# Prompt attention: where the softmax scale is applied, and which operand of the values product is held

**Profiler page.** How to read it: one execution, slowest core, us unless ns; L and a number is a source line. 1 busy time by engine, 2 the same in 40 slices (tenths; PEclk the granted TensorE clock), 3 DMA queues, 4 the chain that set the end, 5 groups by cost and what they waited for, 6 DMA issues and landing times. The chain is left out here.

```text
span 2991.0 us, 60241 instructions
## 1 busy us (share of the span) xinstructions
PE 2811.2 (94%) x24873; PEld 2558.0 (86%) x24873; DVE 1741.4 (58%) x3025; ACT 1077.3 (36%) x2174; POOL 1212.0 (41%) x835
## 2 busy tenths in 40 slices
PE   6999999999999989999999997898989999999996
PEld 4887776666668989999999987877989999999996
DVE  5341245588864876666652276975586666664234
ACT  4511026522225633333320145765553333331111
POOL 2411137733325544444431145784544444433202
PEclk8999989999999999999999998998999999999998
DMA  9555400187743313232382323111232323254422
GB/s 313 185 181 195 137 22 1 52 281 273 278 155 102 118 60 102 103 107 98 102 293 104 126 83 92 43 33 50 83 100 84 109 90 115 89 213 167 148 83 83
DMA packets 232396, 377.87 MB, mean 126 GB/s; under 512 B 14523, under 2 KB 155196, under 8 KB 223669
## 3 DMA queue, kind: packets, MB, share of 16 engines
q1 hardware_dynamic: 200108, 253.95, 25.8%
q0 software_dynamic: 11776, 75.50, 7.2%
q10 hardware_dynamic: 20240, 44.57, 4.1%
HBM read 298.71 MB, written 73.28 MB: 124 GB/s over the span
## 5 line engine op out<-in xcount | busy, mean ns | idle before, releaser
L804 PE MATMUL ps<-HS,w_split 128*128 128x272 f32 x1920 | 272.3, 292 | 23.1 <-POOL w_split L1397 9.8
L804 PEld LDWEIGHTS ps<-HS,w_split 128*128 128x128 f32 x1920 | 253.1, 190 | 28.7 <-ACT sg L1061 14.3
L820 PE MATMUL ps<-HS,w_ring 128*128 128x272 f32 x1920 | 274.7, 290 | 0.0
L820 PEld LDWEIGHTS ps<-HS,w_ring 128*128 128x128 f32 x1920 | 255.4, 190 | 0.0
L2328 PEld LDWEIGHTS ps<-HS_in,w_split 128*128 128x128 f32 x1728 | 223.8, 192 | 28.7 <-issue 18.0
L1799 DVE TENSOR_TENSOR Y<-Y,ps 128x272 f32<-128x272 f32 x256 | 111.9, 437 | 224.9 <-PE ps L820 224.9
L2328 PE MATMUL ps<-HS_in,w_split 128*128 128x272 f32 x1728 | 234.8, 295 | 8.5 <-DVE HS_in L2548 8.4
L1397 POOL TENSOR_TENSOR w_split<-w_raw,w_split 128x512 fp32r<-128x512 f32 x120 | 169.9, 1429 | 156.1 <-ACT w_split L1053 156.1
L775 PE MATMUL ps<-HS,w_ring 128*128 128x272 f32 x1344 | 179.3, 294 | 18.0 <-PEq L3466 11.4
L775 PEld LDWEIGHTS ps<-HS,w_ring 128*128 128x128 f32 x1344 | 175.1, 193 | 20.3 <-POOLq L1446 11.6
L1397 POOL TENSOR_TENSOR w_ring<-w_raw,w_ring 128x512 fp32r<-128x512 f32 x40 | 61.1, 1528 | 270.0 <-ACT w_ring L1053 270.0
(11 more groups left out here) (503 smaller groups left out, 6384.2 us busy)
## 6 DMA issues: line engine op xcount, KB each, us to landing
hid_spill<-hid SPq DMA_DIRECT2D x40, 1088.0 KB, 7.4
w_mod_half<-w_mod_in SPq DMA_DIRECT2D x40, 1024.0 KB, 6.5
HS<-hid_spill ACTq DMA_DIRECT2D x32, 1088.0 KB, 10.7
w_raw<-w_ffn_gate_in SPq DMA_DIRECT2D x44, 512.0 KB, 4.1
w_raw<-w_ffn_up_in SPq DMA_DIRECT2D x44, 512.0 KB, 4.7
w_raw<-w_ffn_down_in SPq DMA_DIRECT2D x44, 512.0 KB, 4.6
x_part<-x_spill SPq DMA_DIRECT2D x54, 272.0 KB, 3.0
x_spill<-Y SPq DMA_DIRECT2D x12, 1088.0 KB, 5.6
```

The lines of the kernel that those rows point to most:

```text
L804: ins = pe.matmul(psum(U.banks(u)[b]), part_slot(j, a)[:, k, :], token_part(n, j, e)[:, k, :], start=(j < 3 and k == 0 and i == 0), stop=( ...
L820: ins = pe.matmul(down_bank(n), slots[DOWN_SLOT[t]][:, a, d * P:(d + 1) * P], hid_cols(k, t, q)[:, e, :], start=(t == lo and j == 0), stop ...
```

**Starting point.**

| what | value |
|---|---|
| time, median of 3 runs | 2984.7 us (2984.61 to 2985.17) |
| the profiled execution's own time | 2993.13 us |
| its span | 2991.0 us |
| TensorE (PE) busy | 2811.2 us, 94% |
| VectorE (DVE) busy | 1741.4 us, 58% |
| ScalarE (ACT) busy | 1077.3 us, 36% |
| GpSimd (POOL) busy | 1212.0 us, 41% |
| mean granted TensorE clock | 0.973 |

**Computes.**

```python
def block(args):
    qlb, qpb, blk = args
    q_pos = blk * Q_BLOCK + jnp.arange(Q_BLOCK)
    sc = jnp.where(key_pos[None, :] <= q_pos[:, None], mla_scores(qlb, qpb, ckv, kpe), NEG_INF)
    p = jax.nn.softmax(sc, axis=-1).astype(ckv.dtype)
    return jnp.einsum('bhst,btr->bhsr', p, ckv)
...
yb = jnp.einsum('bhsr,rhv->bshv', o_lat, w_uv).reshape(b, s, N_HEADS_B * V_DIM)
```

**Modification.** The probabilities stay unscaled, so GpSimd's pass over them is gone. In the values product the turned probabilities are the weights (128 x 128) and the values move (64 columns), so queries are on the output's partitions; the two heads of a pair now write two column halves of one bank, one head after the other. VectorE scales each half by its row's inverse into `o_tok`, TensorE transposes that 128 x 128 tile, and ScalarE copies it to `yb`. The small softmax tiles go from four to eight, and the values product runs one step later.

```diff
--- before.py
+++ after.py
@@ -2740,7 +2740,8 @@
         ka = first.keys[:, :].rearrange("p (h n) -> p h n", h=NH)
         va = tile(nc, cm, "v_all", [P, NQ, NH * VD])
         work = tile(nc, cm, "work", [P, 7 * NPR])
-        st = [tile(nc, cm, f"softmax{u}", [P, 4]) for u in range(4)]
+        st = [tile(nc, cm, f"softmax{u}", [P, 4]) for u in range(8)]
+        o_tok = [tile(nc, cm, f"o_tok{u}", [P, P]) for u in range(2)]
         q_sin = [work[:, u * T:(u + 1) * T] for u in range(2)]
         wq = work[:, 3 * NPR:3 * NPR + 3 * NH * P].rearrange("p (k h n) -> p k h n", k=3, h=NH)
         pr = [work[:, u * NPR:(u + 1) * NPR] for u in range(3)]
@@ -2753,6 +2754,7 @@
         (scored, masked, peaked, biased, exped, inverted, normed, turned, t_copied, valued, v_copied) = sems(
             nc, cm, "scored", "masked", "peaked", "biased", "exped", "inverted", "normed", "turned", "t_copied", "valued",
             "v_copied")
+        o_turned, = sems(nc, cm, "o_turned")
         own_scored, own_step, own_exped = sems(nc, cm, "own_scored", "own_step", "own_exped")
         block = cm.enter_context(nc.Block(no_gpsimd_drain=True))
         sc = [c.ps[:, 2 * u:2 * u + 2, :].rearrange("p a n -> p (a n)") for u in range(2)]
@@ -2853,7 +2855,7 @@
                 ins.then_inc(lat_made, 1)
 
             def turn(u):
-                pe.wait_ge(normed, u + 1)
+                pe.wait_ge(exped, u + 1)
                 for j, (lo, hi) in enumerate(pieces(u)):
                     p = first_piece[u] + j
                     if p < 2:
@@ -2885,26 +2887,32 @@
                 pe.wait_ge(t_copied, first_piece[2 * m + 2])
                 if m >= 2:
                     pe.wait_ge(v_copied, m - 1)
-                for k in range(b + 1):
-                    for e in range(2):
-                        u = 2 * m + e
-                        h = head(u)
-                        ins = pe.matmul(c.ps[64 * e:64 * e + 64, 6 + m % 2, 0:P], va[:, k, h * VD:(h + 1) * VD],
-                                        pt[u % 4][:, k * P:(k + 1) * P], start=(k == 0), stop=(k == b))
+                for e in range(2):
+                    u = 2 * m + e
+                    h = head(u)
+                    for k in range(b + 1):
+                        ins = pe.matmul(c.ps[:, 6 + m % 2, 64 * e:64 * e + 64], pt[u % 4][:, k * P:(k + 1) * P],
+                                        va[:, k, h * VD:(h + 1) * VD], start=(k == 0), stop=(k == b))
                 ins.then_inc(valued, 1)
+
+            def turn_out(m):
+                pe.wait_ge(normed, m + 1)
+                pe.transpose(c.ps[:, 6 + m % 2, P:2 * P], o_tok[m % 2][:, :], c.ident).then_inc(o_turned, 1)
 
             scores(0)
             scores(1)
             latents()
-            for u in range(NU + 2):
+            for u in range(NU + 4):
                 if u + 2 < NU:
                     scores(u + 2)
                 if u == NU - 1:
                     own_scores()
                 if 1 <= u <= NU:
                     turn(u - 1)
-                if u >= 2 and (u - 2) % 2:
-                    values((u - 2) // 2)
+                if u >= 5 and u % 2:
+                    turn_out((u - 5) // 2)
+                if 3 <= u < NU + 2 and u % 2:
+                    values((u - 3) // 2)
 
         @block.scalar
         def _(act):
@@ -2927,8 +2935,8 @@
                     act.wait_ge(q_roped, NH)
                 if u >= 3:
                     act.wait_ge(turned, first_piece[u - 2])
-                act.activation(pr[u % 3][:, 0:n], sc[u % 2][:, 0:n], ACT.Exp, bias=st[u % 4][:, 1:2], scale=SCALE,
-                               accum_out=st[u % 4][:, 2:3]).then_inc(exped, 1)
+                act.activation(pr[u % 3][:, 0:n], sc[u % 2][:, 0:n], ACT.Exp, bias=st[u % 8][:, 1:2], scale=SCALE,
+                               accum_out=st[u % 8][:, 2:3]).then_inc(exped, 1)
 
             def copy_turned(u):
                 if u >= 4:
@@ -2940,10 +2948,10 @@
 
             def copy_values(m):
                 i, b = head(2 * m) // 2, blk(2 * m)
-                act.wait_ge(valued, m + 1)
-                act.activation(yb[:, i, b * P:(b + 1) * P], c.ps[:, 6 + m % 2, 0:P], ACT.Copy).then_inc(v_copied, 1)
-
-            for u in range(NU + 3):
+                act.wait_ge(o_turned, m + 1)
+                act.activation(yb[:, i, b * P:(b + 1) * P], c.ps[:, 6 + m % 2, P:2 * P], ACT.Copy).then_inc(v_copied, 1)
+
+            for u in range(NU + 5):
                 if u < NU:
                     exp(u)
                 if 2 <= u < NU + 2:
@@ -2954,8 +2962,8 @@
                         act.activation(own_p[:, i, :], own[:, i * NSA:(i + 1) * NSA], ACT.Exp,
                                        bias=first.own_b[:, i:i + 1], scale=SCALE, accum_out=first.sums[:, i:i + 1]
                                        ).then_inc(own_exped, 1)
-                if u >= 4 and u % 2 == 0:
-                    copy_values((u - 4) // 2)
+                if u >= 6 and u % 2 == 0:
+                    copy_values((u - 6) // 2)
 
         @block.vector
         def _(dve):
@@ -2988,10 +2996,10 @@
 
                 b = blk(u)
                 n = (b + 1) * P
-                s = st[u % 4]
+                s = st[u % 8]
                 dve.wait_ge(scored, u + 1)
-                if u >= 4:
-                    dve.wait_ge(normed, u - 3)
+                if u >= 8:
+                    dve.wait_ge(normed, (u - 8) // 2 + 1)
                 diag = sc[u % 2][:, b * P:n]
                 dve.tensor_tensor(diag, diag, c.causal, ALU.add).then_inc(masked, 1)
                 dve.wait_ge(masked, u + 1)
@@ -2999,8 +3007,18 @@
                 dve.wait_ge(peaked, u + 1)
                 dve.tensor_scalar(s[:, 1:2], s[:, 0:1], -SCALE, None, ALU.mult).then_inc(biased, 1)
 
+            def normalise(m):
+                dve.wait_ge(valued, m + 1)
+                dve.wait_ge(inverted, 2 * m + 2)
+                if m >= 2:
+                    dve.wait_ge(o_turned, m - 1)
+                for e in range(2):
+                    ins = dve.tensor_scalar(o_tok[m % 2][:, 64 * e:64 * e + 64], c.ps[:, 6 + m % 2, 64 * e:64 * e + 64],
+                                            st[(2 * m + e) % 8][:, 3:4], None, ALU.mult)
+                ins.then_inc(normed, 1)
+
             def invert(u):
-                s = st[u % 4]
+                s = st[u % 8]
                 dve.wait_ge(exped, u + 1)
                 dve.reciprocal(s[:, 3:4], s[:, 2:3]).then_inc(inverted, 1)
 
@@ -3014,16 +3032,21 @@
                 invert(u)
                 if u + 2 < NU:
                     maxes(u + 2)
+                if u >= 4 and u % 2 == 0:
+                    normalise((u - 4) // 2)
             step = Link(dve, own_step)
             dve.wait_ge(own_scored, 1)
             step(dve.tensor_tensor(own, own, c.decmask, ALU.add))
             step(dve.tensor_reduce(first.own_m[:, :], own.rearrange("p (i n) -> p i n", i=NPAIR), AX.X, ALU.max))
             step(dve.tensor_scalar(first.own_b[:, :], first.own_m[:, :], -SCALE, None, ALU.mult))
+            normalise(NP2 - 2)
             dve.wait_ge(scored, NU)
             dve.wait_ge(first.kpe_in, 32)
             for g in range(2):
                 if g == 0:
                     dve.wait_ge(first.units_in[0], PAGES_IN)
+                else:
+                    normalise(NP2 - 1)
                 for e in range(2):
                     ins = first.turn_pages(dve, g, e, first.units[0][e][:, G4 * g:G4 * g + G4, :])
                 ins.then_inc(first.turned, 1)
@@ -3052,11 +3075,6 @@
                 pool.wait_ge(qpe_set, r + 1)
             pool.wait_ge(k_made, NH // 2)
             first.gather_pages(pool, c, first.units[0][1], 0, 1, first.units_in[0])
-            for u in range(NU):
-                n = (blk(u) + 1) * P
-                pool.wait_ge(inverted, u + 1)
-                pool.tensor_scalar(pr[u % 3][:, 0:n], pr[u % 3][:, 0:n], st[u % 4][:, 3:4], None, ALU.mult
-                                   ).then_inc(normed, 1)
             pool.wait_ge(scored, NU)
             for e in range(2):
                 first.gather_pages(pool, c, first.units[1][e], 1, e, first.units_in[1])
```

**Estimate beforehand.** TensorE was taken to bound the stage. Values product 30 us, plus transposes 4, less 6 absorbed and 5 from earlier gathers, gave +23 us: 3008 us forecast, range 2999 to 3018.

**After the run.** New time over old: 1.0093, so slower.

The changed kernel takes 3012.55 us (median of 4 runs, 3012.15 to 3014.98) against 2984.93 us (2984.61 to 2986.16): a ratio of 1.0093, 95% interval 1.008 to 1.0105, or 27.6 us slower. The profiled execution of the changed kernel took 3012.51 us, with a span of 3010.6 us.

A forecast was written before the change was run, and what follows sets the result against it.

The forecast's parts named there:

- TensorE bounds the stage and GpSimd does not: Stage from 441 to 588 us: TensorE busy 141.0 of 147 us, GpSimd 109.2, so removing GpSimd's scaling frees a non-pacing engine.
- 6 us on idle time and stalls of TensorE: In the stage, TensorE's idle time and stalls hidden in busy time at the first blocks absorb perhaps 6 us.
- each record of the product would take 0.107 us in place of 0.055: Values product, 128 weight columns and 64 moving: 0.052 us more for each of 576 records, +30 us.
- strongest way to the other side: Values product still steps at 0.055 us, transposes are absorbed, earlier gathers give 5 to 6 us: 2979 us; chance of faster 0.04.
- the 32 output transposes add 4 us: On TensorE, 32 transposes of outputs at about 0.12 us each add 4 us.
- 5 us come back through earlier gathers: Start of the following stage: gathers no longer behind GpSimd's last 2.85 us scaling; some 5 us of waiting come back.

**Why the prediction was right on the time and wrong on what comes back.**

**The main cause.** The change made TensorE's values product slower, on the engine that was the limit. With the division and the output transposes left out of both, the kernel took 2984.0 us with values as weights (64 columns, two heads side by side) and 3007.5 us with probabilities as weights (128 columns); from the first scores to the end of the attention stages that is 470.6 against 495.4 us. The form alone cost 24.8 us, where the whole change cost 27.1 us.

**That TensorE bounds the stage and GpSimd does not: right.** Taking GpSimd's pass of 109 us away, with the old form of the product and the division left out, gained 5.7 us in that stretch and some 4 us in the time (ratio 0.9985, 0.9975 to 0.9996). The prediction had put 6 us on idle time and stalls of TensorE that would absorb part of the added work. That the two sizes agree is in part luck: the run measured waits that went away with GpSimd's pass, 3.6 us of them in the prompt stage and 2.0 us in the next one. What the added work filled was not measured by itself.

**That each record of the product would take 0.107 us in place of 0.055: right in kind, and the net smaller.** The prediction had read the 0.107 us from the query latents' products. Two groups of one timeline give the step without the last record's latency. Before, then in the changed kernel, then with twice the moving columns:

```profile
487.64 0.88 PE L2892 MATMUL ps<-work,v_all 128*64 128x128 f32 x12
509.24 1.75 PE L2892 MATMUL ps<-work,v_all 128*64 128x128 f32 x28
510.92 0.70 PE L2842 MATMUL ps<-k_all,q_all 96*128 96x256 f32 x2
```

```profile
490.60 1.46 PE L2894 MATMUL ps<-v_all,work 128*128 128x64 f32 x12
514.30 3.24 PE L2894 MATMUL ps<-v_all,work 128*128 128x64 f32 x28
517.37 0.65 PE L2844 MATMUL ps<-k_all,q_all 96*128 96x256 f32 x2
```

```profile
490.57 1.51 PE L2894 MATMUL ps<-v_all,work 128*128 128x128 f32 x12
514.26 3.29 PE L2894 MATMUL ps<-v_all,work 128*128 128x128 f32 x28
```

(1.75 - 0.88) / 16 = 0.054 us before; (3.24 - 1.46) / 16 = 0.111 us after; and (3.29 - 1.51) / 16 = 0.111 us with 128 moving columns. For 576 records that is 33 us, more than the 30 us predicted from the 0.107. But the old form also had a fixed part: its 28 records reach the next instruction after 510.92 - 509.24 = 1.68 us, 0.16 us more than 28 x 0.054, while the new form's 517.37 - 514.30 = 3.07 us is all steps. Without 0.16 to 0.2 us in each of 32 groups, 26 to 28 us are left, and 24.8 us were measured. In a pass of eight blocks at full clock the kernel with the old form took 35.99 us and the one with the new form 41.78 us; the 5.8 us between them, four times, are 23.2 us.

That the weights' side sets the step is shown by two runs of the changed kernel with one size altered. Twice the moving columns left the step at 0.111 us, and a pass of eight blocks at 42.92 us against 42.93 us. The 128 columns of weights put in two halves side by side took 1.85 us for 56 records in place of 3.24 us for 28, and the kernel 2997.6 us in place of 3012.5 us. Whether one tile of 64 columns alone would be cheaper was not run. The prediction's strongest way to the other side, that the 0.107 us was peculiar to the latents, was wrong: their 64 rows by 128 columns of weights step at 0.213 us at a clock of 0.50, which by estimate is 0.107 us at 1.00, and the new form stepped at 0.111 us. The trace of the kernel before could have told as much: at full clock eight transposes, with 128 columns on both sides, take 1.09 us, so over 0.1 us each and not 0.055 us.

The Trainium skill, "TensorE: Matmul & The Clock Gate", section "LDWEIGHTS (loading the stationary operand)", says that a weight load goes by the number of columns and not of rows, about the columns over 1.2 in ns; by that rule an estimate for 128 columns is 107 ns. The trace agrees: 111 ns a record for 128 rows, and for the latents' 64 rows 213 ns at a clock of 0.50, by estimate 107 ns at 1.00. The same page, section "The mechanism", says that a weight load overlaps products in flight only where their row groups differ, but also that one bound for the background weight buffer is pulled ahead of them. The measurement goes against the first and is as the second has it: all 128 rows are in use, and 64 more moving columns still changed nothing.

The Trainium skill, "TensorEngine Tiling (Array Packing)", section "When to Use Tiling", recommends for a moving side of 64 columns to swap the operands and use two column tiles, which is the form that the kernel had. Its section "Key Properties" says that tiles can load and compute in parallel, and that a change of tiling mode drains the engine. The trace agrees with the first: two halves step at 0.029 us a record. It fits the second: a group in the divided form costs some 0.16 us beside its steps; that this is the drain is not shown.

**That the 32 output transposes add 4 us: right, but only part of what goes with them.** The whole changed kernel's stretch is 8.0 us longer than with the scaling and the output transposes left out. One pass of eight blocks, from one block 0 values product to the next, takes 42.9 us against 41.8 us, so four passes give 4.6 us. Most of the rest is at the end of the stage, which the prediction left out. VectorE runs in order, and its last scaling stands between its turns of the first pages. It waits for the last values product, and then turns pages while TensorE stands still:

```profile
610.36 0.48 DVE L3016 TENSOR_SCALAR o_tok<-ps,softmax 128x64 f32<-128x64 f32 x2 [2.54 <-PE ps L2894]
610.75 1.24 DVE L2716 STREAM_TRANSPOSE k_all<-pages_ckv 128x1024 f32<-128x1024 f32 x1
611.91 1.20 DVE L2716 STREAM_TRANSPOSE k_all<-pages_first 128x1024 f32<-128x1024 f32 x1
613.03 0.46 DVE L2719 STREAM_TRANSPOSE k_all<-pages_kpe 128x128 f32<-128x128 f32 x2
```

The next stage's first product starts at 614.04 us, after a gap of 2.83 us. With that scaling behind the page turns the gap was 0.83 us and the stretch 2.3 us shorter. The whole time did not resolve it (ratio 1.0099, 1.008 to 1.0119), and what comes behind the stage varied by more than 2 us from trace to trace.

**That 5 us come back through earlier gathers: wrong.** This is the step that failed. The gathers did start earlier, 19.3 us ahead of the next stage's first product where it had been 4.6 us, and VectorE's wait of 6.35 us for them is gone. The first of them, before and then after:

```profile
584.57 1.00 POOL L2706 DMA_INDIRECT q_all<-cache_ckv_in,ckv_rows  x1 [0.15 <-issue]
```

```profile
594.67 0.94 POOL L2706 DMA_INDIRECT q_all<-cache_ckv_in,ckv_rows  x1 [162.76 <-PE ps L2844]
```

But from that first product to L775 it is 901.1 - 589.2 = 311.9 us before and 926.0 - 614.0 = 312.0 us after. The stage's next gathers are issued only as its own scores are done, so they move with the stage however early the first ones were. The first gather that the next stage issues, and TensorE's scores that follow, before and then after:

```profile
591.92 0.94 POOL L2706 DMA_INDIRECT q_all<-cache_ckv_in,ckv_rows  x1 [5.10 <-PE ps L3183]
602.93 4.57 PE L3183 MATMUL ps<-k_odd,q_rows 32*64 32x256 f32 x80 [5.47 <-issue]
```

```profile
618.36 0.94 POOL L2706 DMA_INDIRECT q_all<-cache_ckv_in,ckv_rows  x1 [21.50 <-PE ps L3201]
629.19 2.99 PE L3201 MATMUL ps<-k_odd,q_rows 32*64 32x256 f32 x35 [0.82 <-issue]
```

TensorE stood still for 5.47 us in one piece before; after, it goes through the same stretch in small pieces with pauses between. Before, the clock was granted at 0.50 from 598.1 to 608.4 us; after, from 613.8 to 617.3 us and from 627.5 to 634.3 us, so for some 10 us in both. The first product with values comes 21.6 and 22.0 us after the first scores of the stage. With GpSimd's pass alone taken away, 2.0 us came back here (309.9 us), which is no more than this start varied between runs (19.6 to 23.1 us). Which of the queries' own loads, the new gathers and the clock ends the wait last was not tried.

Put together for the stretch: +24.8 for the form, +8.0 for scaling and transposes on the way out, -5.7 for GpSimd's pass, 27.1 us. The predicted sum had 30 + 4 - 6 - 5 = 23 us. So the form was 5 us cheaper than predicted, the way out 4 us dearer, and the 5 us expected back did not come. That the first two misses nearly cancel is luck; the third is why the time lies 4.6 us over the 3008 us predicted. By place, the prompt stage was to lose 28 us and lost 27.2 us, and the next stage was to give 5 us back and gave nothing.

**What to carry to other kernels.**

When TensorE is the limit, an f32 product with a short moving side (here 64 and 128 columns) is priced by its weights' side: keep the 64-column operand as weights, in column tiles side by side, rather than the 128-column one. Freeing a less busy engine is worth only the waits for it that the rows show. An operation added to an engine that runs in order delays all that stands behind it, so look at what the engine does last before a stage ends; and an early transfer was worth nothing here, where the stage behind it issues its next ones only as its own scores are done.

**What the runs showed of the hardware.**

- With 128 columns of f32 weights, 64 and 128 moving columns cost the same: 0.111 us a record, at full clock.
- Two 64-column tiles loaded side by side step at 0.029 us a record with 64 moving columns and at 0.054 us with 128. There the moving side sets the step.
- A group in column tiles costs some 0.14 to 0.16 us beside its steps when it stands among products that use the whole array; the whole form shows no such part.
